# Issuing the second input half earlier, loading ScalarE tables ahead of norms, and reordering the mixer's work in a hybrid decoder kernel

## The diff under test

Four things: the wait ahead of the load of the second input half is gone; ScalarE runs a dummy Exp on a spare column ahead of each norm's wait; the norm products of VectorE get letters of their own (h and i) and the first half of the final ones is taken two at a time after the last embedding pieces; and the mixer's ticks, the plan strings, the order of the first projections and the order of own part against tails on each engine are new (O is own part first, T is tails first; row 1 is pass 0). The lower bound's sigmoid at the start goes ahead of the Exp and Ln on the lambdas.

```diff
--- before.py
+++ after.py
@@ -37,15 +37,15 @@
 NPAR = _off
 
 STEPS = [("hg", 0), ("rg", 0), ("hg", 1), ("rg", 1), ("hg", 2), ("rg", 2), ("sc", 0), ("sc", 1)]
-PROJ = {"hg": (15, 6, 9, 12), "rg": (0, 3), "sc": (20, 22, 18)}
+PROJ = {"hg": (9, 6, 15, 12), "rg": (0, 3), "sc": (20, 22, 18)}
 YORDER = [3, 0, 4, 1, 5, 2, 6, 7]
 
 TICKS = [
     {"hg": {"decay": 3, "exps": 3, "scan": 3, "keyed": 4, "keys": 5, "states": 6, "out": 7, "root": 9, "y": 10},
      "rg": {"conv": 1, "cast": 2, "gates": 3, "exps": 3, "scan": 5, "square": 7, "root": 8, "y": 9},
-     "sc": {"conv": 1, "mul": 3, "square": 6, "root": 8, "y": 8}},
-    {"hg": {"decay": 2, "exps": 4, "scan": 4, "keyed": 4, "keys": 6, "states": 7, "out": 9, "root": 9, "y": 10},
-     "rg": {"conv": 1, "cast": 2, "gates": 4, "exps": 4, "scan": 5, "square": 5, "root": 8, "y": 9},
+     "sc": {"conv": 1, "mul": 2, "square": 5, "root": 8, "y": 8}},
+    {"hg": {"decay": 3, "exps": 4, "scan": 3, "keyed": 4, "keys": 6, "states": 7, "out": 9, "root": 10, "y": 10},
+     "rg": {"conv": 1, "cast": 2, "gates": 4, "exps": 4, "scan": 4, "square": 6, "root": 7, "y": 8},
      "sc": {"conv": 1, "mul": 2, "square": 7, "root": 8, "y": 8}},
 ]
 
@@ -89,6 +89,12 @@
 
 
     ups = {m: iter(range(FC)) for m in range(NTILE)}
+    ffn, mix = ({m: iter(range(KC)) for m in range(NTILE)} for _ in range(2))
+    begun = set()
+
+    def after(m):
+        return ("mix", m + 1) if m + 1 < NTILE else ("fin", m - 1)
+
     downs = {m: iter([(f, n) for f in range(2) for n in range(KC)]) for m in range(NTILE)}
     embeds, ws, es = ({m: iter(range(KC)) for m in range(NTILE)} for _ in range(3))
 
@@ -110,9 +116,13 @@
             elif ch in "eE":
                 yield ("E", m + (ch == "e"), next(es[m + (ch == "e")]))
             elif ch in "FG":
+                begun.add(m + (ch == "G"))
                 yield ("N", "ffn", m + (ch == "G"))
+            elif ch in "hi":
+                yield ("X", "ffn", m + (m + 1 in begun), next(ffn[m + (m + 1 in begun)])) if ch == "h" else (
+                    "X",) + after(m) + (next(mix[m]),)
             elif ch == "N":
-                yield ("N", "mix", m + 1) if m + 1 < NTILE else ("N", "fin", m - 1)
+                yield ("N",) + after(m)
             elif ch in "ab":
                 yield ("A", m, next(embeds[m] if ch == "a" else second), int(ch == "b"))
             elif ch in "KL":
@@ -126,11 +136,18 @@
         yield from stage(PLAN[m], m)
 
 
+
+PE_ORDER = [{"hg": "TTTT", "rg": "TT", "sc": "TTO"},
+             {"hg": "TTTT", "rg": "TT", "sc": "TTT"}]
+ACT_ORDER = [{"hg": "OTTT", "rg": "TT", "sc": "TTT"},
+             {"hg": "TTTT", "rg": "TT", "sc": "TTT"}]
+DVE_ORDER = [{"hg": "OOTT", "rg": "TT", "sc": "TTT"},
+             {"hg": "TTTT", "rg": "TO", "sc": "TTO"}]
 FIRST = "MMMMMMMMMMMMMMMMMMMMMMMM"
-PLAN = ["MMMMMMWEMWEWEWEWEWEWEMWEMFMuuuMuuuMuMuuuuMudMdMdMddMMdddMMMMuuMuuuuuuuTudTdTTdTddTdddwewepwepwepwepwepweepwGpp",
-        "uNuuuuMMuMMuuuMuMuuMdMdMMMddMMdMMddMMdMMuuuMuMuMuuMuMuuTdTdTdTdTdTddwdeweweppwepwepwepwepweGpp",
-        "uNuuMuMuMuMuMuuuMuMudMMdMdMdMMdMdMddMMuMMuuuMMuMuuMuMuuTdTdTdTddTTdddweweepwpwepwepwepwepweGpp",
-        "uNuuuuuuuuuuudddddddduuuuuuuuuuddddddddaaaaaaaa bb K bbbbbb L"]
+PLAN = ["MMMMMMMWEWWEWEMEWEWEEMWEWFhhhhhhhhMMuuuuMuuuMuuuuMudMddMMddMMdddMMMuMuMuuuuuuTuudTdTTTdddTdddeewwpwepwepewpwepwepewGhhhhhhhhpp",
+        "uuNiiiiiiiiuuuMMuMMuuuMuMuuMddMMMMddMMdMMddMMdMMuuuMMuuMuuMuuMuTdTTTddddTTddwdewewepweppwepweweppweGhhhhhhhhpp",
+        "uNiiiiiiiiuMuuuMMMuMuuuuMuMudMMdMMddMMddMddMMMuMMuuuMMuMuuMuMuuTdTTddTddTTdddweweepwpwepwepwepweweGhhhhhhhhppp",
+        "uNiiiiiiiiuuuuuuuuuuudddddddduuuuuuuuuuddddddddaaaaaaaa bb K bbbbbb L"]
 
 
 class Mixer:
@@ -138,25 +155,36 @@
 
 
 
-    def __init__(self, step, first):
+
+    def __init__(self, step, first, own_first):
         self.tails = [first]
+        self.own_first = own_first
         self.step = step
         self.todo = [(m, kind, c) for m in range(NTILE) for kind, c in STEPS]
         self.own = None
         self.left = 0
 
-    def tick(self, m, project):
+    def run_tails(self):
         for g in list(self.tails):
             if next(g, "over") == "over":
                 self.tails.remove(g)
+
+    def tick(self, m, project):
         if not project:
+            self.run_tails()
             return
         if self.left == 0:
             args = self.todo.pop(0)
             assert args[0] == m
             self.own = self.step(*args)
-            self.left = len(PROJ[args[1]])
+            self.kind = args[1]
+            self.left = len(PROJ[self.kind])
+        early = self.own_first[m == 0][self.kind][len(PROJ[self.kind]) - self.left] == "O"
+        if not early:
+            self.run_tails()
         next(self.own)
+        if early:
+            self.run_tails()
         self.left -= 1
         if self.left == 0:
             self.tails.append(self.own)
@@ -205,6 +233,7 @@
     carS = sb("carS", [128, 3, 64], F32)
     carB = sb("carB", [128, 64], BF16)
     eGl = sb("eGl", [128, 16], F32)
+    spare = sb("spare", [128, 1], F32)
     zero2 = sb("zero2", [128, 2], BF16)
     rsN = sb("rsN", [128, TW], F32)
 
@@ -598,7 +627,7 @@
 
         pp_at, wg_at = {}, {}
         e.wait_ge(*at("consts"))
-        mixer = Mixer(step, second_norm())
+        mixer = Mixer(step, second_norm(), PE_ORDER)
         for name, *key in plan():
             if name == "S":
                 begin()
@@ -633,10 +662,15 @@
                 kw["scale"] = scale
             return e.activation(out=out, in_=in_, func=func, **kw)
 
+        def table():
+
+            act(spare[:], cons[:, 0:1], AF.Exp)
+
         last_norm = {"at": None}
 
         def norm(kind, m):
 
+            table()
             e.wait_ge(*full(kind, m))
             if last_norm["at"] is not None:
                 e.wait_ge(*at(*last_norm["at"]))
@@ -906,23 +941,24 @@
                     act(r, ps[:, HALF[0]], AF.Ln, cons[:, 0:1]).then_inc(*hit("ln_half"))
                     e.wait_ge(*at("ln_half"))
                 else:
+                    table()
                     e.wait_ge(*full("mix", 0))
                     act(r, ps[:, HALF[1]], AF.Ln, cons[:, 0:1]).then_inc(*frees("mix", 0))
                     e.wait_ge(*freed("mix", 0))
                 act(r, r, AF.Exp, scale=-0.5).then_inc(*hit("rsN", "mix", 0, hb))
                 if hb == 0:
                     e.wait_ge(*at("par"))
+                    e.wait_ge(*at("lbd", DEPTH - 1))
+                    act(der[1][:, 6:9], der[1][:, 6:9], AF.Sigmoid).then_inc(*hit("lb", DEPTH - 1))
                     for l in range(DEPTH):
                         dd = der[l]
                         act(dd[:, 0:3], pc(l, "rg_lam", 0, 3), AF.Exp, scale=-1.0).then_inc(*hit("elam", l))
                         e.wait_ge(*at("elam", l))
                         act(dd[:, 0:3], dd[:, 0:3], AF.Ln, 1.0).then_inc(*hit("sp", l))
-                    e.wait_ge(*at("lbd", DEPTH - 1))
-                    act(der[1][:, 6:9], der[1][:, 6:9], AF.Sigmoid).then_inc(*hit("lb", DEPTH - 1))
             last_norm["at"] = ("h_mix", 0, KC - 1, 1)
             e.wait_ge(*at("der", DEPTH - 1))
 
-        mixer = Mixer(step, second_norm())
+        mixer = Mixer(step, second_norm(), ACT_ORDER)
         for name, *key in plan():
             if name == "S":
                 begin()
@@ -1194,12 +1230,24 @@
                 e.wait_ge(*at("xb", m, n))
             xs = x_res[:, n, HALF[hb]]
             tt(xs, xs, tm[:, HALF[0]], ALU.add).then_inc(*hit("x_pleh", m, n, hb))
+            for k in left[:2]:
+                end_product(m, left.pop(0), 0)
+
+        left = []
 
         def end_norm(m, hb):
-            e.wait_ge(*at("rsh", m, hb))
+
+            if hb == 0:
+                left.extend(range(KC))
+                return
             for k in range(KC):
-                xs = x_res[:, k, HALF[hb]]
-                stt(xs, xs, pc(DEPTH - 1, "g_fin", k), rsN[:, HALF[hb]]).then_inc(*hit("finh", m, k, hb))
+                end_product(m, k, 1)
+
+        def end_product(m, k, hb):
+            if k == 0:
+                e.wait_ge(*at("rsh", m, hb))
+            xs = x_res[:, k, HALF[hb]]
+            stt(xs, xs, pc(DEPTH - 1, "g_fin", k), rsN[:, HALF[hb]]).then_inc(*hit("finh", m, k, hb))
 
         e.wait_ge(*at("cst"))
         e.tensor_copy(out=cbf[:], in_=rsN[:, 0:384])
@@ -1248,15 +1296,14 @@
                     for l in range(DEPTH):
                         derived(l)
 
-        mixer = Mixer(step, second_norm())
+        mixer = Mixer(step, second_norm(), DVE_ORDER)
         for name, *key in plan():
             if name == "S":
                 begin()
             elif name in "MT":
                 mixer.tick(key[0], name == "M")
-            elif name == "N":
-                for k in range(KC):
-                    normed(*key, k)
+            elif name == "X":
+                normed(*key)
             elif name == "E":
                 w_out(*key)
```

(1 more changed line is left out.)

## What the kernel has to compute

```python
for i in range(2):
    h = rmsnorm(x, norm_mix_gain[i])
    z = h @ w_in[i]                                 # 1024 -> 3072
    a_u, a_gate, b_q, b_f, b_v, b_g, c_b, c_c, c_v = split(z)
    y_a = rglru_group(a_u, a_gate, ...)             # "rg": conv 4, gates, scan
    y_b = hgrn2_group(b_q, b_f, b_v, b_g, ...)      # "hg": chunks of 64, outer-product state
    y_c = shortconv_group(c_b, c_c, c_v, ...)       # "sc": b * conv3(c * v)
    x = x + concat(y_a, y_b, y_c) @ w_out[i]        # each group with a norm per head
    x = x + conv_ffn(rmsnorm(x, norm_ffn_gain[i]), ...)   # 1024 -> 2x2816, conv3, silu, -> 1024
    gate = sigmoid(x @ ple_w_gate[i])
    x = x + gate * (p[i] @ ple_w_proj[i])
return rmsnorm(x, final_norm_gain)
```

## Where the time went without the edit

| | |
|---|---|
| time, median of 3 | 1786.99 us |
| profiled execution: time, and span of its slowest core | 1785.09 us, 1784.0 us |
| PE (TensorE) busy | 1639.6 us, 92% |
| DVE (VectorE) busy | 1165.8 us, 65% |
| ACT (ScalarE) busy | 1123.8 us, 63% |
| ACT_TABLE_LOAD | 122 of 1283 ns, 156.5 us |
| chain that ended last | PE 69%, DVE 12%, ACT 11%, issue 6% |
| granted clock, mean of the core | 0.97 |

### Profiler output for the unedited kernel

The page is one execution under the profiler, slowest core; times in us unless marked ns, Lnnn a source line. Parts: engine busy times, 40 slices in busy tenths (PEclk is TensorE's granted clock), DMA queues, the critical chain, the costliest instruction groups (busy, mean ns, idle before and its releaser), DMA issues.

```text
span 1784.0 us, 26853 instructions; the slowest of 8 cores (1776.6 to 1784.0 us)
## 1 busy us (share of the span) xinstructions
PE 1639.6 (92%) x8996; PEld 761.4 (43%) x8996; DVE 1165.8 (65%) x1249; ACT 1123.8 (63%) x1283; POOL 234.9 (13%) x446
## 2 busy tenths in 40 slices
PE   4677898999999989999999999998999998999996
PEld 1343444445444434444444444444444443444442
DVE  3558637957774468766777458676578446965736
ACT  3887656874775357777686346857677535744734
POOL 1100111111111111111111111111111211111110
PEclk8888999999999999999999999999999999999998
DMA  7734343434545769525444948732544665955452
GB/s 154 154 60 84 72 70 53 66 55 74 80 77 89 165 147 246 91 38 88 66 72 57 207 85 234 159 56 49 83 66 71 118 143 141 249 94 78 66 95 95
DMA packets 84947, 185.00 MB, mean 104 GB/s; under 512 B 9424, under 2 KB 10064, under 8 KB 84816
## 3 DMA queue, kind: packets, MB, share of 16 engines
q0 software_dynamic: 63648, 115.76, 42.0%
q1 hardware_dynamic: 21168, 67.52, 12.1%
HBM read 269.62 MB, written 29.36 MB: 168 GB/s over the span
## 4 chain that ended last, share of the span: by engine, by line
PE 69%; DVE 12%; ACT 11%; issue 6%; DMA 1%; SPq 0%; DVEq 0%; ACTq 0%; POOL 0%; POOLq 0%
PE ps_u L352 48%; PE ps_u L528 14%; ACT L634 2%; ACT sb_cv L634 2%; DVE sb_h L960 2%; DVE sb_cv L960 2%; ACT sb_rgA L634 1%; DVE sb_x_res L957 1%; PE ps_u L361 1%; DVE sb_hgB L960 1%; DVE sb_hgC L986 1%; PE ps_u L410 1%; PE ps_u L581 1%; PE ps_u L566 1%; ACT sb_hgB L634 1%
## 5 line engine op out<-in xcount | busy, mean ns | idle before, releaser
L352 PE MATMUL ps_u<-sb_h,sb_wbf 128*128 128x512 bf16 x4448 | 998.6, 384 | 33.9 <-DVE sb_h L960 9.9
L352 PEld LDWEIGHTS ps_u<-sb_h,sb_wbf 128*128 128x128 bf16 x4448 | 435.2, 99 | 577.3 <-issue 79.8
L960 DVE SCALAR_TENSOR_TENSOR sb_cv<-sb_pre,sb_par,sb_cv 128x1024 bf16<-128x1024 bf16 x352 | 435.4, 1278 | 130.3 <-ACT sb_cv L634 130.2
L528 PE MATMUL ps_u<-sb_a_buf,sb_wbf 128*128 128x512 bf16 x1408 | 312.9, 382 | 15.2 <-DVE sb_a_buf L957 9.5
L634 ACT ACT_TABLE_LOAD x122 | 156.5, 1283 | 100.8 <-PE ps_u L352 52.6
L528 PEld LDWEIGHTS ps_u<-sb_a_buf,sb_wbf 128*128 128x128 bf16 x1408 | 137.7, 98 | 185.7 <-issue 24.5
L634 ACT ACTIVATE sb_cv<-ps_u,sb_par 128x1024 bf16<-128x1024 f32 x176 | 196.7, 1117 | 27.1 <-DVE sb_a_buf L957 27.1
L957 DVE TENSOR_TENSOR sb_x_res<-sb_x_res,ps_u 128x1024 f32<-128x1024 f32 x72 | 87.3, 1218 | 145.4 <-PE ps_u L528 127.7
L634 ACT ACTIVATE sb_pre<-ps_u 128x1024 bf16<-128x1024 f32 x176 | 179.3, 1019 | 0.1
L1292 POOL DMA_DIRECT2D sb_wbf<-w_up x176 | 93.0, 529 | 583.1 <-PE ps_u L352 497.8
L634 ACT ACTIVATE sb_h<-sb_x_res 128x1024 bf16<-128x1024 f32 (+1 forms) x64 | 60.1, 946 | 107.1 <-DVEq L1169 89.4
(11 more groups left out here) (156 smaller groups left out, 1372.3 us busy)
## 6 DMA issues: line engine op xcount, KB each, us to landing
sb_wbf<-w_up POOLq DMA_DIRECT2D x176, 256.0 KB, 4.2
sb_wbf<-w_in POOLq DMA_DIRECT2D x96, 256.0 KB, 4.6
sb_wbf<-w_down POOLq DMA_DIRECT2D x88, 256.0 KB, 4.3
sb_x_res<-xs SPq DMA_DIRECT2D x24, 512.0 KB, 9.3
sb_x_res<-x SPq DMA_DIRECT2D x16, 512.0 KB, 6.7
sb_wbf<-w_out POOLq DMA_DIRECT2D x32, 256.0 KB, 9.8
sb_wbf<-w_pgate POOLq DMA_DIRECT2D x32, 256.0 KB, 7.7
xs<-sb_x_res SPq DMA_DIRECT2D x16, 512.0 KB, 11.2
```

Of the source, the lines that this page charges most:

```text
L352: m = e.matmul(ps[:, HALF[tb]], w[:, 128 * (k - k0):128 * (k - k0) + 128], src[:, k, ts_of(t, tb)], start=first and q == 0, stop=stop and ...
L528: i = e.matmul(ps[:, HALF[tb]], w[:, o:o + 128], a_buf[:, k, HALF[tb]], start=k == 0, stop=k == HC - 1, skip_group_check=True)
L960: return e.scalar_tensor_tensor(out=out, in0=a, scalar=s, in1=b, op0=op0, op1=op1)
```

## A guess before measuring

TensorE, busy for 92% of the span, was taken to set the time, leaving only its 144 us idle to win. Terms of 3 + 5 + 1.5 + 4.5 = 14 us gave 1773 us, range 1761 to 1786.

## On the chip

The kernel now needs 1.0% less time.

The changed kernel took 1768.32 us, the median of 4 runs (1767.51 to 1768.78), beside 1787.45 us for the kernel before: a ratio of 0.9895, with a 95% interval from 0.9883 to 0.9908. That is 19.1 us faster; the forecast was 1773 us. Beside the first four experiments, on one chip, the kernel before took 1785.0 us and the changed one 1767.7 us, 17.3 us less.

What follows compares the result with a forecast made beforehand.

Steps and rivals of the forecast that it cites:

- The two large terms: Table loads run while ScalarE idles, 5 us won, and the new order of mixer ticks, 4.5 us won.
- the two small ones: Second half of x loaded earlier at the start, 3 us won, and final products spread, about 1.5 us won.
- TensorE's idle time of 144 us: Whole span: TensorE is busy for 92%, so the change can only win part of its 144 us idle.
- The early half: At the start: second half of x loaded from about 11 us, squares up to 6 us earlier, 3 us counted.
- the doubt: At the start: two weight pieces share the DMA engines with 2 MB more; 3 of 6 us counted.
- The table loads: Start, four later norms ahead of feed-forward, two at end: loads run while ScalarE idles; up to 9 us, 5 counted.
- The new order: Mixer ticks: no TensorE work removed, some chains shorter; 3 us of early idle plus 1.5 from later mixers, 4.5 us.
- grouping Ln and Exp: ScalarE in the mixers: saves table loads of 1.28 us, not on the bottleneck, and shortens some chains.
- The forecast risk: Every mixer: decays and scans a tick later, TensorE waits more; with late early weights about 1792 us; slower 0.10.
- Spreading the final products: At the end: last embeddings go on beside the first block of final products; about 1.5 of 3.40 us won.

Runs made afterwards that it cites:

- the first four experiments: Changed kernel again, with the second-half wait put back, without dummy Exps, and kernel before with only the new order: 1767.7, 1766.1, 1777.1 and 1776.4 us.

## Looking back

### Why the prediction came out right, and where it missed

**The size and the side.** The forecast was 14 us less, 1773 us, and the kernel took 1768.3 us, 19.1 us less. The main cause of the outcome is the new order of the work together with the dummy Exps ahead of the norms: with the order alone (plan strings, ticks and own part against tails) the kernel went from 1785.0 to 1776.4 us, and with the dummy Exps alone taken out of the changed kernel it went from 1767.7 to 1777.1 us. The early input half took something off this gain. In steps on one chip: the order takes 8.6 us off (1785.0 to 1776.4), early half, spread products and the moved sigmoid add 0.7 (to 1777.1), and the dummy Exps take 9.4 off (to 1767.7). Every term of the sum was off, two of them in sign. The two large terms were each about half of what they measured and the two small ones had the wrong sign; that these misses partly cancel is luck, and the forecast of 14 us came near 19 us partly by it.

**What bounds the kernel.** It was argued that only TensorE's idle time of 144 us could be won. On the median core that held for most of the gain: idle time went from 147.7 to 137.9 us and busy time from 1630.2 to 1628.0 us, with the same 8996 matmuls. From the slowest core before to the slowest after it did not: idle time went down by 4.7 us (144.4 to 139.7) and busy time by 11.7 us (1639.6 to 1627.9). Busy time is not fixed, since part of it is run at the lower clock: 60.8 us of it on the median core before and 51.1 us after.

**The early half, counted as 3 us won, was a loss of 1.6 us.** With only its wait put back the changed kernel took 1766.1 us against 1767.7. The prediction had the doubt, that the weight pieces share the DMA engines with 2 MB more, but not its size: with the early half the third weight piece came 7 us later (29.09 against 22.06 us), TensorE took up its early projections only then, and the squares that were ready at 30.3 us waited until 36 us for it.

**The table loads, counted as 5 us, were 9.4 us.** In the changed kernel without the dummy Exps TensorE idles 4.5 us more, which is the 5 us forecast, and is busy 3.9 us more, which the forecast did not have: behind one norm 48 matmuls took 12.21 us at a granted clock of 0.72 in place of 10.52 us at 1.00. That is seen around three norms, those ahead of the feed-forward of passes 1 to 3. The new order alone runs about 3.3 us of busy time at the lower clock around each of them, where the median core of the kernel before has none, and in the changed kernel the dummy Exps take 2.8 to 3.4 us of such time off at each. So part of what they gained is a loss that the new order had brought. These two parts can't be added up from elsewhere. With the dummy Exps put into the kernel before, in its old order, idle time was 7.6 us less, busy time 7.8 us more, and the median core as long as before (1778.1 against 1778.7 us). With the new plan strings as well, but still the old ticks, idle time stayed the same (140.1 and 140.4 us) and busy time was 7.7 us less, with 59.0 us of it at the lower clock in place of 76.2.

**The new order, counted as 4.5 us, was 8.6 us.** The mechanism, that waits of TensorE get shorter, held: idle time went down by 10.3 us with the order alone. The prediction looked at 46 to 180 us for 3 us of it. With the order alone 2.4 us were won there (37.8 to 35.4 us idle on core 5), and 4.4 us in the changed kernel (38.1 to 33.7 us, slowest cores). The rest came later. Over the whole span TensorE waited 12.9 to 15.1 us less for keys, feed-forward products, norm products and head norms, part of which came back as other waits. With the old ticks and engine orders back in the changed kernel it took 1773.8 us, 6.1 us more. How the 8.6 us without dummy Exps divide between ticks and plan strings is not shown. That grouping Ln and Exp saves loads was wrong: there were 122 before, 124 with the order alone and 124 in the changed kernel, and 122 with the old ticks back. The forecast risk, that decays and scans a tick later would make TensorE wait more for keys and states, did not come: with the order alone it waited 10.0 us for keys instead of 15.6, and 8.1 us instead of 8.9 for the states. The risk's 1792 us is not what its words give: a quarter more than 38 us is 9.5 us, which gives 1796.5 us, and 1792 us comes out only with the 5 us of the loads won as well.

**Spreading the final products, counted as 1.5 us, cost about 1 us.** The forecast took it from the 3.40 us that five of the eight products stood on the chain before. The stretch to read is that from the first half's last Exp to the last block of products. The kernel with the new order alone has the products in a block, the changed kernel without the dummy Exps has them spread, and neither has a dummy Exp there (timelines, core 5 of each):

```profile
1744.52 0.63 ACT L663 ACTIVATE sb_rsN<-sb_rsN 128x512 f32<-128x512 f32 x1
...
1764.51 5.39 DVE L996 SCALAR_TENSOR_TENSOR sb_x_res<-sb_x_res,sb_par,sb_rsN 128x512 f32<-128x512 f32 x8 [4.18 <-ACT sb_rsN L663]
```

```profile
1745.99 0.63 ACT L663 ACTIVATE sb_rsN<-sb_rsN 128x512 f32<-128x512 f32 x1
...
1767.03 5.39 DVE L996 SCALAR_TENSOR_TENSOR sb_x_res<-sb_x_res,sb_par,sb_rsN 128x512 f32<-128x512 f32 x8 [4.39 <-ACT sb_rsN L663]
```

From start to start that is 1764.51 - 1744.52 = 19.99 us in a block and 1767.03 - 1745.99 = 21.04 us spread; over the cores the medians are 20.0 and 21.05 us. The dummy Exp then saves 0.8 us of the same stretch in the changed kernel (1757.13 - 1736.90 = 20.23 us), and not the load's 1.28 us, because it goes ahead of the last square, whose input is there at 1753.56 us, before the load ends (changed kernel, core 5):

```profile
1752.72 1.28 ACT L663 ACT_TABLE_LOAD   x1
...
1754.01 0.20 ACT L663 ACTIVATE sb_spare<-sb_cons 128x1 f32<-128x1 f32 x1
1754.12 0.61 ACT L663 ACTIVATE sb_a_buf<-sb_x_res 128x512 bf16<-128x512 f32 x1
```

**The slowest core.** The forecast was for the kernel as one core. On one chip the median core gained 14.9 us and the time 17.3 us, as the cores came closer together: 2.4 us of the gain is that.

### What to carry to other kernels

A wait of TensorE can be paid twice, as idle time and as a lower clock behind it (0.9 and 1.7 us at one norm here), and a change that shortens waits can also bring the clock down somewhere else; so judge a part of such a change with idle and busy time of equal matmuls side by side, and don't add up parts that were measured in another order. An earlier load of what isn't needed next delays what is: ask what the engine does in the moment the early data is there. A dummy activation that loads a table belongs behind the last work of its engine that something waits for.

### What the runs showed that was not expected

- The same dummy Exps made no difference to the median core in the old order (1778.1 against 1778.7 us) and gave 9.4 us in the new one.
- At equal idle time (140.1 and 140.4 us) new plan strings took 7.7 us off TensorE's busy time, as 17.2 us less of it ran at the lower clock.
- With the dummy Exps alone in the old order, one pair of neighbouring cores stood at a granted clock of 0.81 from 540 to 700 us in the profiled execution, and a pair took 1801 to 1806 us in all four. What sets it off is open.
- A table load ahead of the Ln cost TensorE 2.6 us at one norm: 0.9 us of wait and 1.7 us of low clock.
- The new order alone cut TensorE's idle time by 10.3 us, and yet brought the clock down around three norms where on the median core it had stood at 1.00.
